# State-space input kept as four time steps by 32 channels in the partitions of a decoder-layer kernel

## The diff under test

The projected input is turned once more: for each pair of groups (32 channels) and each half of a piece (four steps), a DMA inside SBUF puts four steps by 32 channels into the 128 partitions (`U`). The state-input products then contract over all 128 partitions. The kernel of the convolution is made in four groups of products and kept as `KT`; GpSimd copies eight sliding windows of it per quarter, and TensorE transposes them into `KW`, whose 128 by 32 blocks the inner convolution uses. `uT` has three buffers in place of one of full size. The orders of all engines' programs in the stage are rewritten to match.

```diff
-    uT = at(nc, "uT", [128, 4, 8, NCH], BF16, U_AT)
-    LA = at(nc, "LA", [128, 4, 8, 2, 128], BF16, LA_AT)
+    U = at(nc, "U", [128, 16, 2, NCH], BF16, U_AT)
+    LA = at(nc, "LA", [128, 16, 2, 2, 128], BF16, LA_AT)
     LC = at(nc, "LC", [128, 8, 2, 16, 32], BF16, LC_AT)
-    KC = at(nc, "KC", [128, 4, 8, 128], BF16, KC_AT)
+    KW = at(nc, "KW", [128, 4, 8, 128], BF16, KC_AT)
+    KT = at(nc, "KT", [128, 4, 32, 11], BF16, KC_AT + 5376)
+    uT = [K.pastT[:].rearrange("p a b c -> p (a b c)").bitcast(BF16)[:, 0:8 * NCH].rearrange("p (s c) -> p s c", s=8),
+          at(nc, "uT_odd", [128, 8, NCH], BF16, CP_AT)[:], K.gy5Tf[:, 1, :].rearrange("p (s c) -> p s c", s=8)]
+    uT.append(uT[1])
...
-    WPS = ([lend("y", 128, 2048).rearrange("p (s r a b c) -> p s r a b c", s=2, r=2, a=16, b=2) for i in range(2)] +
-           [at(nc, "WP2", [128, 2, 2, 16, 2, 16], F32, U_AT + 8704)[:]])
-    WP = [WPS[0], WPS[1], WPS[2], WPS[0]]
-    ktmp = K.junk[:].bitcast(F32).rearrange("p (q c) -> p q c", q=4)
+    WH = [at(nc, "WP_high", [128, 2, 16, 2, 16, 4], F32, U_AT)[:], lend("y", 128, 4096).rearrange("p (q a g b r) -> p q a g b r", q=2, a=16, g=2, b=16)]
...
+            def U_turn(q):
+                e.wait_ge(s_ua, 5 * q + 5)
+                for i in range(4):
+                    for hf in range(2):
+                        e.dma_start(out=U[:, 4 * q + i, hf, :], in_=uT[q][32 * i:32 * i + 32, 4 * hf:4 * hf + 4, :]).then_inc(s_U[q], 16)
+            e.wait_ge(s_lps, 8)
+            U_turn(0)
+            U_turn(1)
...
             past_in(1)
+            U_turn(2)
             fin_out(0)
...
             e.wait_ge(s_b7, B7_AT["past2"])
             past_in(3)
+            U_turn(3)
...
+            def K_windows(q):
+                if q == 0:
+                    e.wait_ge(s_kt, 9)
+                    e.wait_ge(s_sq, 17)
+                else:
+                    e.wait_ge(s_wps, q)
+                first = KT[:, q, :, 0:4]
+                slid = bass.AP(tensor=first.tensor, offset=first.offset, ap=[first.ap[0], [1, 8], [11, 32], [1, 4]])
+                e.tensor_copy(K.junk[:].rearrange("p (w g r) -> p w g r", w=8, r=4), slid).then_inc(s_kwin, 1)
...
             def la_turn(i):
-                sg, jj = divmod(i, 2)
-                e.wait_ge(s_wp, 2 * sg + 2)
+                hf, q = 1 - i // 4, i % 4
+                e.wait_ge(s_wp, 8 - 4 * hf)
                 if i:
                     e.wait_ge(s_la, i)
-                for q in range(4):
+                for k in range(4):
                     for ri in range(2):
-                        ins = e.transpose(pp[2][:, (2 * q + ri) * 128:(2 * q + ri + 1) * 128],
-                                          WP[sg][:, jj, ri, 4 * q:4 * q + 4, :, :].rearrange("p a b c -> p (a b c)"), ident[:])
+                        ins = e.transpose(pp[2][:, (2 * k + ri) * 128:(2 * k + ri + 1) * 128],
+                                          WH[hf][:, ri, 4 * q + k, :, :, :].rearrange("p g b r -> p (g b r)"), ident[:])
                 ins.then_inc(s_lps, 1)
 
-            def kc(n):
-                sg, jj = tau_place(KC_ORDER[n])
-                e.wait_ge(s_wp, 2 * sg + 2)
-                if n == 0:
-                    e.wait_ge(s_wc, 4)
-                elif n < 3:
-                    e.wait_ge(s_CT, 7)
-                elif n == 3:
-                    e.wait_ge(s_kc, 1)
-                elif n < 6:
-                    e.wait_ge(s_smp, 2)
+            def k_products(b):
+                bank = pb[3]
+                e.wait_ge(s_wp, 8)
+                if b:
+                    e.wait_ge(s_kt, 5)
+                e.wait_ge(s_CT, 7)
+                e.wait_ge(s_wc, 4)
+                for ql in range(2):
+                    for hf in (1, 0):
+                        for ri in range(2):
+                            for i in range(4):
+                                pr = 4 * (2 * b + ql) + i
+                                c0 = ql * 256 + hf * 128
+                                ins = e.matmul(bank[32 * i:32 * i + 32, c0:c0 + 128], CP[:, ri, pr, :, :].rearrange("p c d -> p (c d)"),
+                                               WH[hf][:, ri, pr, :, :, :].rearrange("p g b r -> p (g b r)"), start=(ri == 0), stop=(ri == 1),
+                                               tile_position=(0, 32 * i))
+                ins.then_inc(s_kps, 1)
+
+            def k_window(q):
+                bank = pb[4 + q % 2].bitcast(BF16)
+                e.wait_ge(s_kwin, q + 1)
+                if q < 2:
+                    e.wait_ge(s_smp, q + 1)
                 else:
-                    e.wait_ge(s_kc, kc_done(n - 1))
-                for q in range(4):
-                    for ri in range(2):
-                        ins = e.matmul(pb[KC_BANK[n]][:, q * 128:(q + 1) * 128], WP[sg][:, jj, ri, 4 * q:4 * q + 4, :, :].rearrange("p a b c -> p (a b c)"),
-                                       CP[:, ri, 4 * q:4 * q + 4, :, :].rearrange("p a b c -> p (a b c)"), start=(ri == 0), stop=(ri == 1))
-                ins.then_inc(s_kps, 1)
+                    e.wait_ge(s_kw, q - 1)
+                for w in range(8):
+                    ins = e.transpose(bank[:, w * 128:(w + 1) * 128], K.junk[:, w * 128:(w + 1) * 128], K.identb[:])
+                ins.then_inc(s_wps, 1)
...
             def la(n):
-                q, hp = divmod(n, 2)
                 if n:
                     e.wait_ge(s_Sfree, n)
-                e.wait_ge(s_ua, 5 * q + 5)
+                else:
+                    e.wait_ge(s_kt, 9)
+                e.wait_ge(s_U[n // 2], 128)
+                if n == 0:
+                    e.wait_ge(s_la, 8)
                 for ri in range(2):
-                    for s_ in range(8):
-                        for par in range(2):
-                            i = 2 * hp + par
-                            rws = slice(32 * i, 32 * i + 32)
-                            ins = e.matmul(pb[2 * ri + par][:, 0:NCH], LA[rws, q, s_, ri, :], uT[rws, q, s_, :],
-                                           start=(s_ == 0), stop=(s_ == 7), tile_position=(32 * i, 0))
+                    for par in range(2):
+                        for hf in range(2):
+                            ins = e.matmul(pb[2 * ri + par][:, 0:NCH], LA[:, 2 * n + par, hf, ri, :], U[:, 2 * n + par, hf, :], start=(hf == 0), stop=(hf == 1))
                 ins.then_inc(s_sps, 1)
...
-                for tau in range(j + 1):
-                    e.matmul(pb[y_bank(q, j)][:, 0:NCH], KC[:, q, tau, :], uT[:, q, j - tau, :], start=(tau == 0), stop=False)
+                for hf in range(1 + j // 4):
+                    for i in range(4):
+                        e.matmul(pb[y_bank(q, j)][32 * i:32 * i + 32, 0:NCH], KW[:, q, 7 - j + 4 * hf, 32 * i:32 * i + 32], U[:, 4 * q + i, hf, :],
+                                 start=(hf == 0), stop=False, tile_position=(0, 32 * i))
...
             proj(0, 3)
             proj(0, 4)
+            k_window(0)
+            k_window(1)
+            proj(1, 0)
             la(0)
-            kc(4)
-            proj(1, 0)
-            kc(5)
-            la(1)
+            k_window(2)
             proj(1, 1)
-            kc(6)
+            k_window(3)
             proj(1, 2)
             row(1)
-            kc(7)
+            la(1)
             proj(1, 3)
             proj(1, 4)
+            row(2)
...
+            def k_window(q):
+                e.wait_ge(s_wps, q + 1)
+                e.copy(KW[:, q, :, :].rearrange("p w c -> p (w c)"), pb[4 + q % 2].bitcast(BF16)).then_inc(s_kw, 1)
...
             def u_evict(q, b):
                 t0, tn = TBS[b]
-                if (q, b) == (1, 0):
-                    e.wait_ge(s_mo[0], 16)
+                if b == 0:
+                    if q == 0:
+                        e.wait_ge(s_wp, 8)
+                    elif q == 1:
+                        e.wait_ge(s_kps, 2)
+                    elif q == 2:
+                        e.wait_ge(s_lps, 8)
+                    else:
+                        e.wait_ge(s_U[1], 128)
                 e.wait_ge(s_ups, u_count(q, b))
-                e.copy(uT[:, q, :, t0 // 8:(t0 + tn) // 8], pb[6][:, 0:tn].rearrange("p (c s) -> p s c", s=8)).then_inc(s_ua, 1)
+                e.copy(uT[q][:, :, t0 // 8:(t0 + tn) // 8], pb[6][:, 0:tn].rearrange("p (c s) -> p s c", s=8)).then_inc(s_ua, 1)
...
-            def wp_group(sg):
-                W = WP[sg]
-                j0 = 6 - 2 * sg
-                if sg:
-                    e.wait_ge(s_wp, 2 * sg)
-                if sg < 2:
-                    e.wait_ge(s_wpz, sg + 1)
-                elif sg == 2:
+            def wp_group(g):
+                W = WH[1 - g // 2]
+                r0 = 2 * (g % 2)
+                if g:
+                    e.wait_ge(s_wp, 2 * g)
+                if g == 0:
+                    e.wait_ge(s_wpz, 2)
+                elif g == 2:
                     e.wait_ge(s_zact, 1)
-                else:
-                    e.wait_ge(s_lps, 2)
```

(214 more changed lines are left out.)

44 lines of the change are left out of this document (10 added, 34 removed).

## The program it belongs to

```python
D_MODEL, SEQ, S5_GROUPS, S5_GROUP, S5_STATE = 1024, 2048, 32, 16, 64
h = rms_norm(x, norm1_g) * (1 + scale_m) + shift_m
z = h @ w_in                                  # [S5 input 512 | gMLP u | gMLP v | gate_a | gate_b]
# s5_scan(u):
a_bar = exp(lam * dt)
b_bar = ((a_bar - 1.0) / lam)[..., None] * complex(b_re, b_im)
bu = einsum('gph,ntgh->ntgp', b_bar, u)       # 16 channels -> 64 complex states, per group
bu = bu.at[:, 0].add(a_bar * h0)
h_t = a_bar * h_(t-1) + bu_t                  # associative scan over t
y = real(einsum('ghp,ntgp->ntgh', c, h)) + d_skip * u
# then: gelu(y) @ w_s5_glu, a gated MLP branch, sigmoid merge, w_out, residual,
# and a ConvFFN (causal depthwise conv of width 3) with its residual and a final RMSNorm
```

## The kernel as it stood

| | |
|---|---|
| time, median of 3 | 1096.96 us |
| profiled execution, its own time | 1104.42 us |
| its span (slowest core, core 5) | 1102.9 us |
| spans of the eight cores | 1085.2 to 1102.9 us |
| granted TensorE clock of the cores, mean | 0.978 to 0.989 |
| TensorE busy, whole span | 1031.6 us (94%) |
| VectorE busy | 732.9 us (66%) |
| ScalarE busy | 518.7 us (47%) |
| GpSimd busy | 293.5 us (27%) |

### Its profile

The page is one execution under the profiler, slowest core; times in us unless marked ns, Lnnn a source line. Parts: engine busy times, 40 slices in busy tenths (PEclk is TensorE's granted clock), DMA queues, the critical chain, the costliest instruction groups (busy, mean ns, idle before and its releaser), DMA issues. The chain is left out here.

```text
span 1102.9 us, 19066 instructions; the slowest of 8 cores (1085.2 to 1102.9 us)
## 1 busy us (share of the span) xinstructions
PE 1031.6 (94%) x6632; PEld 555.6 (50%) x6632; DVE 732.9 (66%) x1193; ACT 518.7 (47%) x741; POOL 293.5 (27%) x270
## 2 busy tenths in 40 slices
PE   4798998989999999999998899999999999998996
PEld 4786643555555444444444344444445555553443
DVE  5966997746666555554997677775227999995222
ACT  5588464634444455544555444443115555552211
POOL 1001122342001101102001455543224544432222
PEclk9999988989999999999999999999999999998999
DMA  9983238985002406722994999973325664530322
GB/s 151 218 203 71 45 60 122 174 99 83 1 2 35 62 23 84 138 69 96 260 281 112 163 111 127 133 94 52 119 101 111 78 71 62 71 49 8 108 104 95
DMA packets 128427, 111.58 MB, mean 101 GB/s; under 512 B 33284, under 2 KB 114980, under 8 KB 128268
## 3 DMA queue, kind: packets, MB, share of 16 engines
q0 software_dynamic: 102576, 52.47, 38.8%
q1 hardware_dynamic: 25756, 57.88, 17.0%
HBM read 142.83 MB, written 19.41 MB: 147 GB/s over the span
## 5 line engine op out<-in xcount | busy, mean ns | idle before, releaser
L2012 PE MATMUL pp<-hT,gy_region 128*128 128x512 bf16 (+1 forms) x1376 | 302.5, 380 | 6.4 <-DMA gy_region<-w_up 3.9
L2012 PEld LDWEIGHTS pp<-hT,gy_region 128*128 128x128 bf16 x1376 | 132.9, 97 | 167.5 <-issue 10.2
L2024 PE MATMUL pp<-wdn,aT 128*128 128x512 bf16 x748 | 162.8, 381 | 0.0
L1923 POOL TENSOR_TENSOR aT<-Cg,Cv 128x1024 bf16<-128x1024 f32 (+1 forms) x44 | 103.3, 2348 | 164.1 <-DVE Cv L2121 101.5
L2024 PEld LDWEIGHTS pp<-wdn,aT 128*128 128x128 bf16 x748 | 73.5, 98 | 88.7 <-issue 1.4
L2075 ACT ACTIVATE junk<-x1t 128x1024 bf16<-128x1024 f32 x17 | 18.0, 1056 | 140.8 <-POOL x1t L1935 140.8
L2048 ACT ACTIVATE Cv<-pp,bcv,wc 128x1024 f32<-128x1024 f32 (+1 forms) x44 | 52.9, 1202 | 63.1 <-PE pp L2012 63.1
L2048 ACT ACTIVATE Cg<-pp,bcv,wc 128x1024 f32<-128x1024 f32 (+1 forms) x44 | 52.9, 1201 | 58.3 <-PE pp L2012 58.2
L1935 POOL TENSOR_TENSOR x1t<-x1t,yt 128x512 f32<-128x512 f32 x34 | 43.0, 1265 | 125.7 <-DVE yt L2164 125.7
L1652 DVE SCALAR_TENSOR_TENSOR tB<-tB,tZ 128x512 f32<-128x512 f32 (+1 forms) x40 | 24.4, 611 | 71.7 <-ACT tZ L1537 71.7
L1467 PE MATMUL pp<-hT,wga 128*128 128x512 bf16 (+1 forms) x320 | 65.4, 347 | 0.0
(11 more groups left out here) (352 smaller groups left out, 1870.0 us busy)
## 6 DMA issues: line engine op xcount, KB each, us to landing
gy_region<-w_up POOLq DMA_DIRECT2D x44, 512.0 KB, 9.0
wad<-w_ada POOLq DMA_DIRECT2D x10, 1024.0 KB, 12.8
xt<-x SPq DMA_DIRECT2D x17, 512.0 KB, 8.5
x1t<-x_scratch SPq DMA_DIRECT2D x17, 512.0 KB, 3.3
y<-x1t SPq DMA_DIRECT2D x17, 512.0 KB, 2.6
wdn<-w_down POOLq DMA_DIRECT2D x8, 704.0 KB, 10.2
xtB<-x SPq DMA_DIRECT2D x9, 512.0 KB, 7.0
x_scratch<-xtB SPq DMA_DIRECT2D x9, 512.0 KB, 10.7
```

The source lines that it names most:

```text
L1923: e.tensor_tensor(aT[:, i, 0:m], Cg[n % 2][:, 0:m], Cv[n % 2][:, 0:m], ALU.mult).then_inc(s_at, 1)
L2012: ins = e.matmul(ps[:, c0:c0 + n_], W[:, k, half, :], h2T[:, k, t0 + c0:t0 + c0 + n_], start=(k == 0), stop=(k == 7))
L2024: ins = e.matmul(ps[:, h * 512:(h + 1) * 512], aT[:, kc, loc:loc + 128], wdn[:, kc, h * 512:(h + 1) * 512], start=(kc == 0), stop=(kc == 21))
```

## Expected

VectorE's scan loop was taken to bound the first stage: 10.5 us of waits and 4 us of evictions go, 4 us of new stalls come, so the kernel ends 10 us sooner, at 1087 us, range 1077 to 1100.

## On the chip

Change in run time: +3.0%.

The changed kernel takes 1130.57 us, the median of four runs (1127.55 us the fastest), against 1096.76 us before: ratio 1.0297, 95% interval 1.0271 to 1.0323. The change is slower by about 33 us. The profiled execution spans 1119.1 to 1129.8 us on the eight cores.

A forecast was written before the change was run, and what follows sets the result against it.

The forecast's parts named there:

- nothing hides the first group of transfers and that the others have slack: First stage, transfers inside SBUF: first group fully exposed, so loop start stays about 114 us; other groups add 4 us of stalls.
- The way in which the kernel could come out slower: Transfers queue behind weight loads, start 8 us late, three later groups stall 4 us each: 1102 us; slower had chance 0.16.
- a group of transfers costs 7 to 8 us: Between a quarter's last eviction and its state-input product: some 7 to 8 us, from eight small issues taking 6.19 us.
- the loop ends 10 us sooner by its lost waits and evictions: VectorE's scan loop loses 10.5 us of waits and 4 us of evictions, gains 4 us of stalls: ends 10 us sooner.
- TensorE loses about 25 us of work, most of it off the path: First stage: cheaper state-input, inner convolution and kernel products, less added transposes, save about 25 us, mostly beside the loop.
- the loop starts at about 114 us as before: VectorE's scan loop: with the first transfer group unhidden, its first unit still starts at about 114 us.

## Looking back

### Why the prediction was wrong

**Main cause.** The kernel became 33 us slower because the first stage became 31.5 us longer. The larger part is the new transfers inside SBUF, which put 8 to 14 us between the last eviction of a quarter and its state-input product: with them taken out of the path (their buffer filled once, early, with other numbers) the kernel took 1111.5 us instead of 1130.6, and the stage ended 23.0 us sooner. The other 8.5 us are a start of VectorE's scan loop that was 12.1 us late without the transfers too (first of its eight units at 123.7 us, against 111.6 us before the change), less the 3.6 us by which the loop and the tail behind it had become shorter.

**That nothing hides the first group of transfers and that the others have slack: this is the step that failed, and it failed both ways.** The first group was nearly hidden: behind the last eviction TensorE had window transposes and a projection to do, and without the transfers the loop started only 1.7 us sooner. The third and fourth groups had no slack. The projections of quarters 2 and 3 (counted from 0) stand in TensorE's program between the outputs of the quarter before, which wait for ScalarE (1.5 us for each output) and for the loop itself. The third quarter's last eviction came at 180.7 us, when VectorE had already been idle for 4.1 us, since 176.6; all of the transfer's length was added to that. VectorE waited 19.9 us before unit 4 (counted from 0), the first of this quarter, and 10.5 us before unit 6, the first of the last quarter. Without the transfers these two waits were 7.2 and 0.2 us on that kernel's slowest core, so some 7 us of the longer one are the late eviction and not the transfer. Taking slack from when the work could be ready, instead of from when the program's order makes it ready, was the error. The way in which the kernel could come out slower was named in the forecast, at 1102 us and with 0.16 of a chance: transfers that queue behind weight loads, a start 8 us late and 4 us of stall for each of three later groups. That mechanism was right and too small: its 12 us of stalls measured 21.6 us, by which the loop was shorter without the transfers. The start was 13.8 us late, but only 1.7 us of that went with the transfers.

**That a group of transfers costs 7 to 8 us: about half of what it was where it mattered.** It was worked out from a row of eight small issues (6.19 us) and a short landing. The third group took 13.6 us. Its issue took 5.4 us, less than forecast, but a 1 MB load of weights went out in the middle of it, and the last three transfers landed 7.7 to 8.9 us after their issue, the first five 2.2 us or less. With the competing load cut to an eighth the same group took 7.0 us; with half as many transfers, all out before the load, 6.1 us (5.2 to 9.5 on the eight cores); with the products of the modulation weights put back in their old places, so that two loads went out beside it, 14.7 us. The Trainium skill, DMA: Bandwidth & Descriptors, section "Issuing engines are not separate DMA queues", says that transfers started by different engines run on the same 16 DMA engines and interleave. The trace agrees: a transfer on one queue took 2.1 us at best and 8.9 us at worst, with a load from another engine's queue beside it.

**That the loop ends 10 us sooner by its lost waits and evictions: too much.** With the transfers out of the way it took 89.1 us from first to last start instead of 92.2, a gain of 3 us. The forecast took away 10.5 us of waits for products. That was the slowest core's figure; the median of the eight cores was 5.7 us. And such waits did not vanish: without the transfers the median inside the loop was 7.9 us. The part of the loop outside these waits became shorter by 5 us, near the 4 us that the forecast had for the kernel products' evictions (a difference of medians; which of VectorE's work it was is not shown).

**That TensorE loses about 25 us of work, most of it off the path: right.** It lost 24 us of busy time (20 net, as the outer products took 16.6 us instead of 12.9), and the loop gained no more than the 3 us above.

**That the loop starts at about 114 us as before: wrong, 125.4 us against 111.6 (medians of the cores).** On the slowest cores, before the change and then in the changed kernel:

```profile
97.19 0.29 DVE L1071 TENSOR_SCALAR dg<-ident,rs_all 128x128 f32<-128x128 f32 x1
...
108.00 2.03 PE L544 MATMUL pp<-uT,LA 32*128 32x272 bf16 x32 [0.50 <-ACT uT L789]
```

```profile
104.62 0.29 DVE L1091 TENSOR_SCALAR dg<-ident,rs_all 128x128 f32<-128x128 f32 x1
...
124.20 1.88 PE L552 MATMUL pp<-U,LA 128*128 128x272 bf16 x8 [2.67 <-DMA U<-pastT]
```

Three things delay it, read from the two traces and only in part tested. VectorE writes the weight products with a stride of four elements, 1.07 us a write instead of 0.69; written without it the loop started 2.2 us sooner. The last block of the input goes through late: its scaling matrix is made at 104.6 us instead of 97.2. And the product with the state-input matrices, which followed the last projection at once (108.0 us), now stands behind two window transposes, each behind a GpSimd copy, one more projection, and 2.7 us of waiting for the first group of transfers (124.2 us). How the start divides among these was not tried.

**A block that moved ahead of the sample rows, which the forecast gave no price.** Before the change VectorE waited 4.8 us for TensorE's transposes of the sample rows and took them up at 102.3 us. In the changed kernel a block of output weights put there ran until 110.1 us, and the sample rows followed it at 110.3 us, though TensorE had finished their transposes about a microsecond before; the projection that needs them began at 112.1 us, against 104.2 before.

### What to carry to other kernels

Before a transfer is put between an eviction and its product, read when the eviction happens in program order and when the consumer runs dry. The time between the two is what can hide a transfer, and here there was none for two of four groups. Take the length from rows with the same neighbours in flight: eight small transfers took 7 to 8 us with no large load behind them and 11 to 14 us when a 1 MB load went out 2.4 us after the first of them. Take the waits that a change should remove from all cores: 10.5 us on the slowest were 5.7 us on the median core. TensorE's 24 us of saved busy time lay beside the limiting loop, which became 3 us shorter at most by it.

### What the runs showed of the hardware

A write of 64 partitions by 512 float32 elements by VectorE took 0.69 us when its elements lay in rows of 16, and 1.07 us when every element lay four elements (16 bytes) from the next. The Trainium skill, SBUF — State Buffer, section "Door 1: The DMA port swizzle", says that SBUF has lines of 16 bytes and that each access that crosses to a new line pays; it gives 4 float32 elements as the stride that is still free. The trace agrees with the first and not with the second: at a stride of 4 the write took 1.55 times as long, and the measurement decides.

Putting the six short rows of matmuls with the modulation weights, 1.9 us each, back in their old places cost 12 us of stage time. With the transfers out of the path it cost 7 us. The moments at which their weight loads went out moved with them, and the third and fourth groups of transfers met these loads; what made the 7 us was not isolated.

In parts of this stage TensorE was granted a lower clock than before the change. Windows on the slowest cores, first before the change, then in the changed kernel (busy us of TensorE, its weight loads, VectorE, ScalarE, GpSimd, then the granted clock, the DMA share and GB/s):

```profile
140.00:160.00 20.00, 17.42 (x126) 7.89 (x123) 18.81 (x29) 15.25 (x16) 3.48 (x5) 0.83 0.36 57
...
180.00:200.00 20.00, 19.18 (x199) 10.82 (x195) 13.43 (x20) 12.02 (x15) 7.81 (x10) 1.00 0.67 109
```

```profile
140.00:160.00 20.00, 8.77 (x43) 3.89 (x43) 18.22 (x26) 7.05 (x9) 3.25 (x4) 0.79 0.77 123
160.00:180.00 20.00, 12.40 (x85) 4.96 (x86) 11.60 (x21) 12.63 (x12) 4.15 (x5) 0.70 0.70 94
180.00:200.00 20.00, 8.21 (x91) 4.15 (x88) 3.46 (x5) 4.74 (x6) 5.17 (x6) 0.66 0.64 101
200.00:220.00 20.00, 16.93 (x166) 8.75 (x166) 17.46 (x27) 13.64 (x18) 6.12 (x7) 1.00 0.67 101
```

Each value is a mean of the levels of 1.2 and 2.4 GHz over its window. In the changed kernel it stood at 0.66 to 0.79 over the stretches in which TensorE was busy 8 to 12 of 20 us. The work behind a wait was longer: the eight state-input products behind the third group took 1.97 us, the next eight 1.10 us. An inner convolution matmul of 32 columns out and 272 in took 276 ns at best and 434 at worst in this stage.
